# Probabilities times values in two passes instead of three, in the attention stage of one Conformer layer

## The edit

The stationary operand is now made of one head's values only: 64 columns of their high part beside 64 columns of their low part. One pass with the high probabilities and one with the low ones give, in rows 0 to 63, the high values' product and, in rows 64 to 127, the low values' product; so a unit has 2 by 2 by 2 = 8 matmuls (and the low-by-low product is computed too). The two halves of the bank must be added: ACT copies rows 64 to 127 into a new buffer `o_raw` (2 KB of each partition) and DVE adds rows 0 to 63 onto it. Only then is the output split: ACT writes the high part from `o_raw`, DVE subtracts, now once for 128 rows of both heads. The banks come free for the next transposes after the sums (`o_summed`), and the output projection waits for one `o_ready` for each unit instead of two.

```diff
-    v_split = at("v_split", 200, [P, 2, 2, P], F32R)
+    v_split = at("v_split", 200, [P, 2, 2, 2, DH], F32R)
+    o_raw = at("o_raw", 202, [P, 4 * P])
...
-                pe.wait_ge(o_ready, 16 * half + 8 * heads + 2 * j + 2)
+                pe.wait_ge(o_ready, 8 * half + 4 * heads + j + 1)
...
                     if b >= 2:
-                        pe.wait_ge(o_ready, b - 1)
+                        pe.wait_ge(o_summed, b - 1)
...
-                        mm = three_passes(banks[2 + s][:, cols],
-                                          [((v_split[:, 0, cc, :], v_split[:, 1, cc, :]),
-                                            (probs_T_hi[:, s, cols], probs_T_lo[:, s, cols]))], True, True)
+
+                        both = v_split[:, cc, s, :, :].rearrange("p v d -> p (v d)")
+                        pe.matmul(banks[2 + s][:, cols], both, probs_T_hi[:, s, cols], start=True, stop=False,
+                                  skip_group_check=True)
+                        mm = pe.matmul(banks[2 + s][:, cols], both, probs_T_lo[:, s, cols], start=False, stop=True,
+                                       skip_group_check=True)
...
-            def take_outputs(u):
+            def low_copies(u):
+
+                if u >= 1:
+                    act.wait_ge(o_ready, u)
+                for s in range(2):
+                    act.wait_ge(pv_done, 2 * u + s + 1)
+                    act.activation(o_raw[64 * s:64 * s + 64, :], banks[2 + s][64:128, :], ACT.Copy).then_inc(o_low_copied, 1)
+
+            def output_hi(u):
                 half, i, j = u // 8, u % 8 // 4, u % 4
...
+                act.wait_ge(o_summed, 2 * u + 2)
+                act.activation(
+                    hT[:, half, 0, 4 * i:4 * i + 4, j * P:(j + 1) * P].rearrange("p e (c q) -> p e c q", c=2),
+                    o_raw[:, :].rearrange("p (c e q) -> p e c q", c=2, e=4), ACT.Copy).then_inc(o_hi_done, 1)
...
             for u in range(8, 16):
-                take_outputs(u - 2)
+                low_copies(u - 2)
                 v_hi(u - 1)
                 exps(u)
+                output_hi(u - 2)
                 take_probs(u - 1)
                 hi_wo(u - 6)
...
-            take_outputs(14)
+            low_copies(14)
             v_hi(15)
+            output_hi(14)
             for t in range(4):
                 square_o(t)
...
-                        take_output(u - 2, s)
+                        sum_output(u - 2, s)
...
+            def sum_output(u, s):
+
+                rows = slice(64 * s, 64 * s + 64)
+                dve.wait_ge(o_low_copied, 2 * u + s + 1)
+                dve.tensor_tensor(o_raw[rows, :], banks[2 + s][0:64, :], o_raw[rows, :], ALU.add).then_inc(o_summed, 1)
+
+            def output_lo(u):
                 half, i, j = u // 8, u % 8 // 4, u % 4
-                rows = slice(64 * s, 64 * s + 64)
-                dve.wait_ge(o_hi_done, 2 * u + s + 1)
+                dve.wait_ge(o_hi_done, u + 1)
...
+                dve.tensor_tensor(heads(1), o_raw[:, :].rearrange("p (c e q) -> p e c q", c=2, e=4),
                                   heads(0).bitcast(F32), ALU.subtract).then_inc(o_ready, 1)
...
                 inverses(u)
+                if u >= 2:
+                    output_lo(u - 2)
                 if u >= 1:
                     take_probs(u - 1)
...
                 inverses(u)
+                output_lo(u - 2)
                 take_probs(u - 1)
...
-            take_outputs(14)
+            sum_output(14, 0)
+            sum_output(14, 1)
             v_lo(15)
+            output_lo(14)
             add_o(1, 0)
```

More of the change, by code:

```diff
@@ L314, in trunk @@
         pv_done = sem("pv_done")
+        o_low_copied = sem("o_low_copied")
+        o_summed = sem("o_summed")
         o_hi_done = sem("o_hi_done")
@@ L620, in turn_block @@
                 elif q and v == 0:
-                    pe.wait_ge(o_ready, 32)
+                    pe.wait_ge(o_summed, 32)
                 elif q and v == 8:
@@ L1233, in v_hi @@
                     act.wait_ge(pv_done, 2 * u)
-                act.activation(v_split[:, 0, :, :], v_at[:, 2 * t:2 * t + 2, i * P:(i + 1) * P], ACT.Copy
+                act.activation(v_split[:, :, :, 0, :],
+                               v_at[:, 2 * t:2 * t + 2, i * P:(i + 1) * P].rearrange("p c (s d) -> p c s d", s=2), ACT.Copy
                                ).then_inc(v_hi_done, 1)
-            def take_outputs(u):
-                half, i, j = u // 8, u % 8 // 4, u % 4
-                for s in range(2):
-                    b = 2 * u + s
-                    rows = slice(64 * s, 64 * s + 64)
[L1242 to L1246, removed]
+            def low_copies(u):
[5 more added lines that the diff above has]
+            def output_hi(u):
+                half, i, j = u // 8, u % 8 // 4, u % 4
+                act.wait_ge(o_summed, 2 * u + 2)
+                act.activation(
+                    hT[:, half, 0, 4 * i:4 * i + 4, j * P:(j + 1) * P].rearrange("p e (c q) -> p e c q", c=2),
+                    o_raw[:, :].rearrange("p (c e q) -> p e c q", c=2, e=4), ACT.Copy).then_inc(o_hi_done, 1)
             def hi_wo(m):
@@ L1296, in _ @@
             hi_wo(11)
-            take_outputs(15)
+            low_copies(15)
+            output_hi(15)
             hi_wo(12)
@@ L1836, in v_lo @@
                 dve.wait_ge(v_hi_done, u + 1)
-                dve.tensor_tensor(v_split[:, 1, :, :], v_at[:, 2 * t:2 * t + 2, i * P:(i + 1) * P],
-                                  v_split[:, 0, :, :].bitcast(F32), ALU.subtract).then_inc(v_split_done, 1)
+                dve.tensor_tensor(v_split[:, :, :, 1, :],
+                                  v_at[:, 2 * t:2 * t + 2, i * P:(i + 1) * P].rearrange("p c (s d) -> p c s d", s=2),
+                                  v_split[:, :, :, 0, :].bitcast(F32), ALU.subtract).then_inc(v_split_done, 1)
             def take_probs(u):
@@ L1844, in take_probs @@
                                       ALU.subtract).then_inc(probs_T_ready, 1)
-            def take_output(u, s):
+            def sum_output(u, s):
[3 more added lines that the diff above has]
+            def output_lo(u):
                 half, i, j = u // 8, u % 8 // 4, u % 4
-                rows = slice(64 * s, 64 * s + 64)
-                dve.wait_ge(o_hi_done, 2 * u + s + 1)
+                dve.wait_ge(o_hi_done, u + 1)
                 def heads(v):
-                    return hT[rows, half, v, 4 * i:4 * i + 4, j * P:(j + 1) * P].rearrange("p e (c q) -> p e c q", c=2)
-                dve.tensor_tensor(heads(1), banks[2 + s][rows, :].rearrange("p (c e q) -> p e c q", c=2, e=4),
+                    return hT[:, half, v, 4 * i:4 * i + 4, j * P:(j + 1) * P].rearrange("p e (c q) -> p e c q", c=2)
+                dve.tensor_tensor(heads(1), o_raw[:, :].rearrange("p (c e q) -> p e c q", c=2, e=4),
                                   heads(0).bitcast(F32), ALU.subtract).then_inc(o_ready, 1)
-            def take_outputs(u):
-                for s in range(2):
-                    take_output(u, s)
             def lo_wo(m):
@@ L1912, in _ @@
             add_o(1, 3)
-            take_outputs(15)
+            sum_output(15, 0)
+            sum_output(15, 1)
+            output_lo(15)
             normed_form(1, 1)
```

## The computation

```python
# 16 query heads, 4 key/value heads, 64 channels each; chunks of 64 tokens
# kb, vb: each chunk's keys and values, those of the chunk before in front (128 keys)
scores = jnp.einsum('bcqkgd,bcskd->bckgqs', q, kb).astype(jnp.float32) * scale
...
probs = jax.nn.softmax(jnp.concatenate([scores, sink], axis=-1), axis=-1)[..., :-1]
o = jnp.einsum('bckgqs,bcskd->bcqkgd', probs.astype(v.dtype), vb)
o = o.reshape(bsz, seq, Q_DIM)
return o @ w_o + b_o
```

## Where the time went without the edit

| | |
|---|---|
| runs, median (lowest to highest) | 1596.32 us (1596.23 to 1596.43) |
| profiled execution, first to last instruction | 1594.7 us |
| PE busy / DVE / ACT / POOL | 99% / 67% / 44% / 4% |
| granted TensorE clock, mean | 0.999 of full speed |
| attention units (first scores to last product with values) | about 743 to 913 us |

### Its profile

One profiled execution on the slowest core, in us unless ns is written; L12 is line 12 of the kernel. 1 busy time (PEld: TensorE's weight loads), 2 busy tenths in 40 slices (PEclk: granted clock), 3 DMA queues, 4 the chain that ended last, 5 costly groups with the idle time before them and its releaser, 6 DMA issues.

```text
span 1594.7 us, 21792 instructions
## 1 busy us (share of the span) xinstructions
PE 1572.1 (99%) x7432; PEld 1308.6 (82%) x7432; DVE 1065.2 (67%) x1827; ACT 700.5 (44%) x1438; POOL 58.7 (4%) x51
## 2 busy tenths in 40 slices
PE   6999999999999999999999999999999999999998
PEld 5888888888888888888888888888888888888886
DVE  7965556565468755953789877766555555497666
ACT  7433333333244444633677755433333333344454
POOL 0000000000000000050222100000000000000000
PEclk9999999999999999999999999999999999999999
DMA  5343222222485333543212422332233332874343
GB/s 175 112 139 120 99 99 99 99 99 99 152 331 184 112 95 97 126 104 82 53 54 67 160 92 80 111 119 101 100 110 116 114 111 73 298 246 138 94 133 119
DMA packets 157734, 195.59 MB, mean 123 GB/s; under 512 B 43616, under 2 KB 96992, under 8 KB 157664
## 3 DMA queue, kind: packets, MB, share of 16 engines
q1 hardware_dynamic: 157520, 194.42, 37.6%
q10 hardware_dynamic: 144, 0.26, 0.0%
HBM read 145.89 MB, written 48.76 MB: 122 GB/s over the span
## 4 chain that ended last, share of the span: by engine, by line
PE 94%; DVE 3%; DMA 1%; ACT 1%; issue 1%; SPq 0%; DVEq 0%; ACTq 0%
PE bank L599 91%; PE bank L820 1%; PE bank L834 1%; DMA stage_u<-in_ffn_w_up 1%; PE bank L629 1%; DVE raw L1506 0%; PE bank L748 0%; DVE hn L1390 0%; DVE buf L1523 0%; DVE slot L1515 0%; DMA a_raw<-hidden_forms 0%; ACT forms L936 0%; DVE slot L1454 0%; DVE forms L1427 0%; ACT x_res L942 0%
## 5 line engine op out<-in xcount | busy, mean ns | idle before, releaser
L599 PE MATMUL bank<-forms,slot 128*128 128x512 f32 x3744 | 851.9, 389 | 1.4 <-DVE forms L1427 0.8
L599 PEld LDWEIGHTS bank<-forms,slot 128*128 128x128 f32 x3744 | 701.8, 188 | 147.9 <-DVE slot L1454 1.0
L599 PE MATMUL bank<-b_ring,a_ring 128*128 128x512 f32 x1848 | 420.6, 389 | 0.2 <-DVE b_ring L1558 0.2
L599 PEld LDWEIGHTS bank<-b_ring,a_ring 128*128 128x128 f32 x1848 | 346.5, 188 | 72.4 <-DVE b_ring L1558 0.6
L999 ACT ACTIVATE buf<-bank 128x512 f32<-128x512 f32 x120 | 71.5, 598 | 334.2 <-PE bank L599 333.0
L1523 DVE TENSOR_TENSOR buf<-buf,bank 128x512 f32<-128x512 f32 x120 | 82.1, 685 | 182.3 <-PE bank L599 94.4
L1017 ACT ACTIVATE a_ring<-a_raw 128x512 fp32r<-128x512 f32 x154 | 97.0, 630 | 211.1 <-DMA a_raw<-hidden_forms 211.1
L1555 DVE TENSOR_TENSOR a_ring<-a_raw,a_ring 128x512 fp32r<-128x512 f32 x154 | 106.0, 688 | 109.1 <-ACT a_ring L1017 109.0
L599 PE MATMUL bank<-w,hT 128*128 128x512 f32 (+1 forms) x576 | 117.0, 359 | 0.6 <-DVE w L1362 0.6
L599 PE MATMUL bank<-hT,w 128*128 128x512 f32 x480 | 114.3, 394 | 0.0
L599 PEld LDWEIGHTS bank<-w,hT 128*128 128x128 f32 x576 | 93.6, 189 | 15.9 <-DVE w L1362 0.8
(11 more groups left out here) (125 smaller groups left out, 1192.4 us busy)
## 6 DMA issues: line engine op xcount, KB each, us to landing
a_raw<-hidden_forms SPq DMA_DIRECT2D x154, 256.0 KB, 2.7
hidden_forms<-buf SPq DMA_DIRECT2D x148, 256.0 KB, 2.1
stage_g<-in_ffn_w_gate SPq DMA_DIRECT2D x22, 1024.0 KB, 5.4
stage_u<-in_ffn_w_up SPq DMA_DIRECT2D x22, 1024.0 KB, 7.9
down_w<-in_ffn_w_down SPq DMA_DIRECT2D x16, 1024.0 KB, 9.0
x_res<-in_x SPq DMA_DIRECT2D x16, 512.0 KB, 8.1
stage_qkv<-in_attn_w_qkv SPq DMA_DIRECT2D x32, 256.0 KB, 3.8
stage_o<-in_attn_w_o SPq DMA_DIRECT2D x64, 128.0 KB, 2.9
```

The lines of the kernel that those rows point to most:

```text
L599: mm = pe.matmul(psum, lhs, rhs, start=(first and n == 0 and v == 0), stop=(last and n == len(parts) - 1 and v == 2), skip_group_check=True)
```

## A guess before measuring

PE, busy 99%, bounds the kernel, but DVE's chain from inverses to next maximum lies close behind and lengthens: 2.8 + 4.2 + 0.6 - 1.0 + 0.8 = +7.4 us, giving 1603.7 us; range 1598.5 to 1606.5.

## Measured

Change in run time: +0.48%.

The changed kernel takes 1604.18 us (median of 5 runs, 1604.14 to 1604.47), the kernel before 1596.43 beside it (5 runs, 1596.23 to 1596.67). The ratio is 1.0048, 95% interval 1.0037 to 1.0060: slower by 7.75 us. The profiled span is 1602.3 us against 1594.7.

The account below looks back on a forecast made before the run.

Parts of the forecast that it names:

- Units 8 to 14: DVE's new subtraction lengthens the chain to the next maximum: 9.51 instead of 9.12 us a unit, +2.8 us in all.
- Units 2, 5, 6, 7: DVE's subtraction is held until POOL's second product ends: 10.14 instead of 9.08 us a unit, +4.2 us in all.
- The comparison of 813.95 with 814.01: Unit 6: POOL starts its second product at 813.95, DVE's subtraction could at 814.01, so POOL is first by 0.06 us.
- The end 0.56 us behind GpSimd's: Unit 6: the blocked DVE subtraction ends at 814.99 + 0.56, 0.56 us after POOL's second product.
- Units 1, 3 and 4: Only PE counts for unit 3, +0.6 us; units 1 and 4 gain PE's 0.48 us each, -1.0 us.
- Behind the units: After the last unit, squares and weight splits come 1.9 us late; PE waits 1.3 us, nets +0.8 us.
- PE's waits: PE waits for DVE's L1860 some 1.5 us in units 2 to 7 and 0.8 us later.
- B: Rival: DVE's subtraction starts before POOL's product before u = 8; +4.0 us, 1600.3 us; chance 0.25 with mixed cases.
- C: Rival: exclusion neither holds for the new subtraction nor delays the inverses; +1.8 us, 1598.1 us; chance 0.08.
- D: Rival: DVE's idle time swallows the subtraction; -5.0 us, 1591.3 us, at the outside 1588.6; chance 0.06.
- The values' splits in runs of 64: DVE's values' splits write runs of 64: no more time taken; at most 0.06 us a unit, 1 us in all.

Follow-up runs that it names:

- the second series: Repeat timing of the changed kernel with only unit 14's output split moved behind the last weights' split: 1603.03 us (5 runs), 1.15 us less than the changed kernel.

## Afterwards

### Why the prediction was right

The time came out within 0.5 us of the forecast, and by the steps that it gives.

- **Units 8 to 14**, +2.8 predicted, +2.9 measured (9.51 us forecast, 9.49 to 9.50 found). L1875 takes 0.66 us there and GpSimd's second product 1.40, as foreseen. What the sum did not see is that ScalarE's list is late by nearly as much: with the subtraction cut to 4 columns the unit still takes 9.35. The sum priced the longer of two paths, and that is enough for a time; as an account of causes it was half.
- **Units 2, 5, 6, 7**, +4.2 predicted, +4.3 measured (10.14 forecast, 10.13 to 10.15 in the first three). The comparison of 813.95 with 814.01 became 815.59 against 815.65: the 0.06 us came out to the hundredth. That VectorE is held until GpSimd is done was read from one addition on 4 columns; letting VectorE go first shows it, with 0.69 us for 1.53. The end 0.56 us behind GpSimd's is stated without its working (the 0.69 of the subtraction less some 0.15 of a 4-column addition that nothing holds, and the 0.02, would give it); it measured 0.55. Unit 7 was taken as one of 9.08 us but lasted 10.13 before; it grew by 1.13 all the same.
- **Units 1, 3 and 4**, -0.4 predicted in sum, -0.3 measured. Unit 3 alone grew by 1.21 instead of 0.6 and unit 4 shrank by 1.06 instead of 0.48: the lag was passed on and swallowed one unit later than supposed, and the two errors of 0.6 us cancel.
- **Behind the units**, +0.8 predicted, +0.8 measured. The squares begin 10.86 us behind the last maximum instead of 8.98, the 1.9 us forecast. But PE's wait at these weights is 0.75 us by starts (919.60 to 920.47, less 0.12) instead of 1.3, and less the 0.48 saved it makes 0.3 of the 0.8. The other 0.58 arose one block earlier (906.86), where VectorE's list is late as in the units ahead, which the prediction left out for the last unit. So the path was right in part, and that the size came out is partly luck. Moving the split gave back 1.15 in the second series.
- **PE's waits** for L1860 were to be some 1.5 us before u = 8 and 0.8 behind it; the brackets say 1.22 and 0.55, the lengths of the units against PE's own 8.60 and 8.64 us say 1.53 and 0.85.
- **The rivals.** B, VectorE first, falls since GpSimd was first; its price of 1600.3 is what the wait on GpSimd makes of the kernel, 1600.25. C falls since the exclusion holds (1.53 us). D, the case that VectorE's idle time swallows the subtraction, falls for the order of the change; with the gap filled by hand the kernel lands at 1591.14, near the 1591.3 given for that case: the idle time was there, but in front of the new instruction. That the two times agree so closely is partly chance, for the parts differ: units 8 to 14 gained 2.3 us against the kernel before, not 1.1. The values' splits in runs of 64 take 0.42 us on VectorE, as before.

### What to carry to other kernels

Ask of an engine that is two thirds busy where in its list the idle time stands: work put behind a wait adds its length to the chain, work put into the wait costs nothing up to the wait's length. Here the same instructions gave 1604.18 and 1591.14 us. Before pricing a saving on the bounding engine, find how far the next engine's chain lies behind it (0.2 us a unit here, against the 0.48 saved), and look for a second path of nearly the same length, since undoing one of two shows little (0.15 us a unit here, 0.53 with both). Where an instruction moves from a bank operand to two SBUF operands, look at what GpSimd does at that moment; a wait on the engine with time to spare can settle a close race.

### What the runs showed of the hardware

- A VectorE instruction with two SBUF operands that begins behind a GpSimd product is held until the product ends, however short it is itself: 0.99 us on 4 columns at GpSimd's side, 0.13 without, and 1.53 against 0.69 on 512. The Trainium skill, page "SBUF — State Buffer", section "Who interferes with whom", says that the order of issue decides who blocks, not the operation's shape; these rows agree, down to 0.06 us.
- It holds the other way round as well: GpSimd's product took 1.40 us instead of 1.04 when VectorE's subtraction had begun 0.16 us earlier, and its own subtraction ended 1.13 to 1.15 us behind VectorE's weights, whether these went on for 0.66 or 0.94 us of it (1.79 and 2.09 us in all). VectorE's low parts, with one operand in a bank, took 1.28 us for two across GpSimd's product (866.40) and clear of it (817.10).
- The granted clock stayed 1.00 in windows with 1.22 us of PE's waiting in 10.13.
